# FFN gate and up of a decoder trunk: two tiles at a time as 2x2 blocks with seven block products, the fourteen low parts of a round on GpSimd

### What does this kernel compute?

```python
x = x + y.astype(x.dtype)
h = rmsnorm(x, w['norm_ffn'][i])
f = (jax.nn.silu(h @ w['ffn_w_gate'][i]) * (h @ w['ffn_w_up'][i])) @ w['ffn_w_down'][i]
x = x + f.astype(x.dtype)
```

### Which lines change?

Instead of taking gate and up as plain products, ten rounds per layer take two output tiles at a time as a product of 2x2 blocks: the weights split into halves of the 1024 inputs and into two output tiles, the activations into halves of the inputs and halves of the tokens (288 each). Seven products of block sums (the Strassen-Winograd form) replace eight block products, for gate and for up, so a round has fourteen operands of 512 columns. Eight sums of weight blocks per round (`sums`) are made by VectorE; four sums of activation blocks (`T1` to `T4`) are made once per layer. Four products are kept apart and joined with ScalarE copies (`q`, `s`, `v`) and VectorE additions (`u2`, `c22`, `c21`). The high parts of all operands are made by ScalarE, the low parts of all fourteen by GpSimd (`BY_VECTOR` is empty), in a ring of seven buffers. The two first output tiles of each layer stay plain. The FFN width is cut into chunks of 8, 8 and 6 tiles, with 3, 4 and 3 rounds; after each chunk its share of the down product is added to `x`. The loops of the FFN are unrolled.

```diff
+WIDTHS = (8, 8, 6)
+ROUNDS = (3, 4, 3)
+RING, PLAIN_OPERANDS, DOWN_OPERANDS = 7, 8, 2 * KT
+PRODUCTS = ("P1g", "P6g", "P7g", "P1u", "P6u", "P7u", "P5g", "P2g", "P5u", "P2u", "P3g", "P4g", "P3u", "P4u")
+BY_VECTOR = ()
...
+        def operand_hi(act, layer, op):
+
+            operand_there(act, layer, op)
+            if op >= RING:
+                act.wait_ge(f_mul, feed.n(layer, op - RING) + 1)
...
+            src = operand(layer, op)
+            nc.scalar.activation(ring_hi[:, feed.slot(layer, op), 0:src.shape[1]], src, ACT.Copy).then_inc(f_hi, 1)
+
+        def operand_lo(eng, layer, op):
+
+            src, r = operand(layer, op), feed.slot(layer, op)
+            n = src.shape[1]
+            eng.wait_ge(f_hi, feed.n(layer, op) + 1)
...
+            for a in range(0, n, 2 * P):
+                piece = slice(a, min(a + 2 * P, n))
+                ins = nc.gpsimd.tensor_tensor(ring_lo[:, r, piece], src[:, piece], ring_hi[:, r, piece].bitcast(F32),
+                                              ALU.subtract)
+            ins.then_inc(f_low[0], 1)
...
+                    for pos in ((0, 7), (2, 11), (3, 9), (5, 13))[s]:
+                        operand_low(sp, layer, feed.round0[q] + pos)
+                    s_sum.wait(sp, layer * feed.rounds + q, ("S3g", "S3u")[s // 2])
...
+                for r in range(ROUNDS[c]):
+                    col = 2 * P * (q + 1)
+                    for s in (0, 2, 1, 3):
+                        given_back(s, q - 1 if r else None, c - 1, plain=q == 0)
+                        fetch(s, KT, wcol((wg, wu)[s // 2], col + s % 2 * P))
...
+            def times(op, out, m_hi, m_lo, start=False, stop=False):
+
+                r = take(op)
+                for j in range(KT // 2):
+                    w1, w2 = ring_hi[:, r, j * P:(j + 1) * P], ring_lo[:, r, j * P:(j + 1) * P]
+                    for n, (w, mv) in enumerate(((w1, m_hi), (w1, m_lo), (w2, m_hi))):
+                        ins = nc.tensor.matmul(out, w, mv[:, j, :], start=start and j == 0 and n == 0,
+                                               stop=stop and j == KT // 2 - 1 and n == 2, skip_group_check=True)
+                ins.then_inc(f_mul, 1)
...
+            def strassen(q):
+                at, now = feed.round0[q], layer * feed.rounds + q
+                for b in range(2):
+                    pair_given_back(q, b)
+                    times(at + 3 * b, first_half(b), b11_hi, b11_lo, start=True)
...
+                    times(at + 3 * b + 1, second_half(b), t_hi[:, 1], t_lo[:, 1], start=True)
...
+                    times(at + 3 * b + 2, apart(b), t_hi[:, 2], t_lo[:, 2], start=True)
+                for b in range(2):
...
+                    r_act.wait(pe, now, ("sg", "su")[b])
+                    times(at + 6 + 2 * b, second_half(b), t_hi[:, 0], t_lo[:, 0])
+                    times(at + 7 + 2 * b, first_half(b), b21_hi, b21_lo, stop=True)
+                for b in range(2):
+                    r_act.wait(pe, now, ("vg", "vu")[b])
+                    times(at + 10 + 2 * b, second_half(b), b22_hi, b22_lo, stop=True)
+                    r_dve.wait(pe, now, ("c22g", "c22u")[b])
...
+                    times(at + 11 + 2 * b, apart(b), t_hi[:, 3], t_lo[:, 3], stop=True)
...
+            own(14, feed.down0[-1] + 8)
...
+            def sums(q, b):
+
+                now, unit_ = layer * feed.rounds + q, feed.unit_round(q)
+                for s in (2 * b, 2 * b + 1):
+                    dve.wait_ge(f_raw[s], feed.landed(layer, unit_))
...
+                a11, a12 = raw[:, 2 * b, 0:512], raw[:, 2 * b, 512:1024]
+                a21, a22 = raw[:, 2 * b + 1, 0:512], raw[:, 2 * b + 1, 512:1024]
+                for name, out, one, other, op in (("S1", w_sum[:, b, 0, :], a21, a22, ALU.add),
+                                                  ("S2", w_sum[:, b, 1, :], w_sum[:, b, 0, :], a11, ALU.subtract),
+                                                  ("S4", w_sum[:, b, 2, :], a12, w_sum[:, b, 1, :], ALU.subtract),
+                                                  ("S3", a21, a11, a21, ALU.subtract)):
+                    s_sum.done(nc.vector.tensor_tensor(out, one, other, op), name + "gu"[b])
+                    s_sum.wait(dve, now, name + "gu"[b])
...
+                for b in range(2):
+                    after((1, 4)[b])
+                    r_act.wait(dve, now, "q" + "gu"[b])
+                    step(nc.vector.tensor_tensor(f_s[:, b, :], f_q[:, b, :], acc[:, b, 1, 0:HALF], ALU.add),
+                         ("u2g", "u2u")[b])
+                r_act.wait(dve, now, "vg")
+                step(nc.vector.tensor_tensor(f_g[:, 1, HALF:T], f_q[:, 0, :], apart(0), ALU.add), "c22g")
+                r_act.wait(dve, now, "vu")
+                step(nc.vector.tensor_tensor(value(t + 1)[:, HALF:T], f_q[:, 1, :], apart(1), ALU.add), "c22u")
+                if more:
+                    sums(q + 1, 0)
+                after(10)
+                step(nc.vector.tensor_tensor(f_g[:, 0, :], pair_view(0), n_rs[:, :], ALU.mult), "fg1")
+                after(11)
+                r_act.wait(dve, now, "sg")
+                step(nc.vector.tensor_tensor(f_g[:, 1, 0:HALF], f_s[:, 0, :], apart(0), ALU.add), "c21g")
+                step(nc.vector.tensor_tensor(f_g[:, 1, :], f_g[:, 1, :], n_rs[:, :], ALU.mult), "fg2")
+                if more:
+                    sums(q + 1, 1)
+                for n in range(2):
+                    r_act.wait(dve, now, f"silu{n + 1}")
+                    step(nc.vector.tensor_tensor(f_g[:, n, :], f_g[:, n, :], n_rs[:, :], ALU.mult), f"n{n + 1}")
+                after(12)
+                step(nc.vector.tensor_tensor(value(t), pair_view(1), f_g[:, 0, :], ALU.mult), "h1")
+                after(13)
+                r_act.wait(dve, now, "su")
+                step(nc.vector.tensor_tensor(value(t + 1)[:, 0:HALF], f_s[:, 1, :], apart(1), ALU.add), "c21u")
+                step(nc.vector.tensor_tensor(value(t + 1), value(t + 1), f_g[:, 1, :], ALU.mult), "h2")
+                for n in range(2):
+                    r_act.wait(dve, now, f"hh{n + 1}")
+                    step(h_low(t + n), f"lo{n + 1}")
```

More of the change, by code:

```diff
@@ L91, in marks @@
         _, raw, _, pair = PHASES[phase]
-        return len(raw) if phase[:4] == "down" else len(pair)
+        return len(pair)
     def unit_mark(self, phase, j):
@@ L98, in sum_mark @@
     def sum_mark(self, phase, n):
-        return 3 * n + 2 if phase[:4] == "down" else n
+        return n
     def split_free(self, phase, i, j, again=False):
@@ L142, in drained, with __init__, n, low @@
         return i * pair.count(pair[n]) + self.pair0[phase][pair[n]] + pair[:n].count(pair[n])
+WIDTHS = (8, 8, 6)
[3 more added lines that the diff above has]
+BY_VECTOR = ()
+RING_AT = (6, 4)
+PLAIN_RAW = ((3, 0, 1, 2), (0, 1, 2, 3))
+DOWN_ORDER = ((0, 0), (1, 0), (0, 1), (1, 1)) + tuple((m, half) for m in range(2, KT) for half in range(2))
+class Feed:
+    def __init__(self):
+        self.round0, self.down0, self.chunk = [], [], []
+        at = PLAIN_OPERANDS
+        low = [0] * PLAIN_OPERANDS
+        for c, rounds in enumerate(ROUNDS):
+            for _ in range(rounds):
+                self.round0.append(at)
+                self.chunk.append(c)
+                low += [int(n in BY_VECTOR) for n in range(len(PRODUCTS))]
+                at += len(PRODUCTS)
+            self.down0.append(at)
+            low += [half if c == len(WIDTHS) - 1 else 0 for _, half in DOWN_ORDER]
+            at += DOWN_OPERANDS
+        self.total, self.on_vector = at, low
+        self.rounds, self.units = sum(ROUNDS), 1 + sum(ROUNDS) + 2 * len(WIDTHS)
+        assert at % RING == 0
+    def n(self, layer, op):
+        return layer * self.total + op
+    def low(self, layer, op):
+        mine = self.on_vector[op]
+        whole = sum(self.on_vector) if mine else self.total - sum(self.on_vector)
+        return mine, layer * whole + sum(v == mine for v in self.on_vector[:op + 1])
+    def slot(self, layer, op):
+        return (RING_AT[layer] + op) % RING
+    def first_round(self, q):
+        return q == 0 or self.chunk[q] != self.chunk[q - 1]
+    def last_round(self, q):
+        return q == self.rounds - 1 or self.chunk[q] != self.chunk[q + 1]
+    def unit_round(self, q):
+        return 1 + q + 2 * self.chunk[q]
+    def unit_down(self, c, m):
+        return 1 + sum(ROUNDS[:c + 1]) + 2 * c + m // 4
+    def down(self, c, m, half):
+        return self.down0[c] + DOWN_ORDER.index((m, half))
+    def landed(self, layer, unit):
+        return 16 * (layer * self.units + unit + 1)
+    def added(self, layer, c, m):
+        return (layer * len(WIDTHS) + c) * KT + m + 1
@@ L257, in build @@
         raw = sb(ctx, "raw", [4, KT * P])
-        w_hi = sb(ctx, "w_hi", [3, KT * P], F32R)
-        w_lo = sb(ctx, "w_lo", [3, KT * P], F32R)
+        ring_hi = sb(ctx, "ring_hi", [RING, KT * P // 2], F32R)
+        ring_lo = sb(ctx, "ring_lo", [RING, KT * P // 2], F32R)
```

(168 more changed lines are left out.)

318 lines of the change are left out of this document (275 added, 43 removed).

### Where does the old version spend its time?

The page is one execution under the profiler, slowest core; times in us unless marked ns, Lnnn a source line. Parts: engine busy times, 40 slices in busy tenths (PEclk is TensorE's granted clock), DMA queues, the critical chain, the costliest instruction groups (busy, mean ns, idle before and its releaser), DMA issues.

```text
span 1870.2 us, 33790 instructions
## 1 busy us (share of the span) xinstructions
PE 1806.0 (97%) x13307; PEld 1749.2 (94%) x13307; DVE 674.9 (36%) x1011; ACT 614.8 (33%) x818; POOL 847.2 (45%) x1055
## 2 busy tenths in 40 slices
PE   8999999988999999999999999999989999999997
PEld 6898989987999999999999999999989999999996
DVE  3446454555222222002354356345445222221002
ACT  4625252434322222114343333324344222222122
POOL 3534444355445445447343344344335454444443
PEclk9999999998999999999999999999999999999998
DMA  5113121211322222233342344134232322222231
GB/s 153 46 42 83 36 80 45 69 46 36 91 79 79 87 81 76 82 86 95 95 120 73 92 130 118 57 120 119 70 100 81 90 79 79 87 81 79 76 90 54
DMA packets 254286, 153.27 MB, mean 82 GB/s; under 512 B 5136, under 2 KB 246549, under 8 KB 254240
## 3 DMA queue, kind: packets, MB, share of 16 engines
q1 hardware_dynamic: 239888, 140.25, 26.0%
q10 hardware_dynamic: 14352, 12.39, 2.0%
HBM read 138.26 MB, written 14.36 MB: 82 GB/s over the span
## 4 chain that ended last, share of the span: by engine, by line
PE 51%; issue 15%; POOL 10%; DVE 2%; ACT 1%; DMA 0%; POOLq 0%; DVEq 0%; ACTq 0%
PE acc L466 49%; POOL w_lo L458 9%; PE mx L1641 1%; PE mx L986 1%; DVE xn_lo L573 0%; DVE yT L618 0%; POOL n_ss L597 0%; DMA out<-y_out 0%; DVE x L632 0%; POOL kdm L1098 0%; DVE y_out L1636 0%; ACT w_hi L450 0%; PE mx L540 0%; DVE n_sq L1477 0%; ACT kq L982 0%
## 5 line engine op out<-in xcount | busy, mean ns | idle before, releaser
L458 POOL TENSOR_TENSOR w_lo<-raw,w_hi 128x256 fp32r<-128x256 f32 x932 | 718.8, 802 | 929.5 <-ACT w_hi L450 929.5
L466 PE MATMUL acc<-xn_hi,w_hi 128*128 128x288 f32 x2608 | 582.4, 305 | 11.8 <-POOL w_lo L458 7.5
L466 PE MATMUL acc<-xn_hi,w_lo 128*128 128x288 f32 x2608 | 561.2, 297 | 0.0
L466 PE MATMUL acc<-xn_lo,w_hi 128*128 128x288 f32 x2608 | 560.4, 297 | 0.0
L466 PEld LDWEIGHTS acc<-xn_hi,w_hi 128*128 128x128 f32 x2608 | 421.6, 190 | 27.5 <-issue 20.9
L450 ACT ACTIVATE w_hi<-raw 128x1024 fp32r<-128x1024 f32 (+1 forms) x237 | 246.5, 1042 | 540.0 <-PE acc L466 533.8
L466 PEld LDWEIGHTS acc<-xn_hi,w_lo 128*128 128x128 f32 x2608 | 422.7, 190 | 0.0
L466 PEld LDWEIGHTS acc<-xn_lo,w_hi 128*128 128x128 f32 x2608 | 422.2, 190 | 0.0
L632 DVE TENSOR_TENSOR x<-acc,x 128x576 f32<-128x576 f32 (+1 forms) x112 | 84.7, 756 | 280.4 <-PE acc L466 278.2
L466 PE MATMUL acc<-h_hi,w_hi 128*128 128x288 f32 x704 | 151.6, 297 | 0.6 <-POOL w_lo L458 0.6
L466 PE MATMUL acc<-h_lo,w_hi 128*128 128x288 f32 x704 | 151.4, 296 | 0.0
(11 more groups left out here) (331 smaller groups left out, 1901.0 us busy)
## 6 DMA issues: line engine op xcount, KB each, us to landing
raw<-in_odd_w_in SPq DMA_DIRECT2D x48, 512.0 KB, 3.8
raw<-in_ffn_w_gate SPq DMA_DIRECT2D x44, 512.0 KB, 3.7
raw<-in_ffn_w_up SPq DMA_DIRECT2D x44, 512.0 KB, 3.7
raw<-in_ffn_w_down SPq DMA_DIRECT2D x32, 512.0 KB, 3.7
raw<-in_even_w_in SPq DMA_DIRECT2D x29, 512.0 KB, 3.9
r_s<-in_state_ret SPq DMA_DIRECT2D x8, 1024.0 KB, 5.6
raw<-in_odd_w_out SPq DMA_DIRECT2D x16, 512.0 KB, 3.8
out<-r_s ACTq DMA_DIRECT2D x8, 1024.0 KB, 4.5
```

What stands on the lines that cost most here:

```text
L458: ins = nc.gpsimd.tensor_tensor(w_lo[:, d, piece], raw[:, s, piece], w_hi[:, d, piece].bitcast(F32), ALU.subtract)
L466: ins = nc.tensor.matmul(out, w, mv[:, tokens], start=first and n == 0, stop=last and n == 2)
```

### How fast was the old version?

| what | value |
|---|---|
| median of 3 runs | 1868.95 us (1867.68 to 1872.65) |
| the profiled execution's own time | 1872.05 us |
| its span (first to last instruction) | 1870.2 us |
| TensorE matmul busy | 1806.0 us (97%), 13307 matmuls |
| GpSimd busy | 847.2 us (45%) |
| VectorE busy | 674.9 us (36%) |
| ScalarE busy | 614.8 us (33%) |
| mean granted TensorE clock | 0.981 |

### What was expected?

GpSimd's low parts, slowed by VectorE, were taken to bound a round at 28.2 us against 25.6. Runs of +7, -3 and -5 us per layer gave -2 for both, hand-overs +9: sum +7, so 1876 us, range 1846 to 1902.

### Did it help?

Slower: a run takes 2.1% more time than it did.

The changed kernel takes 1910.41 us (median of 4 runs, 1906.5 to 1910.48), the kernel before 1869.81 us beside it: 1.0211 times as long, 95% interval 1.0192 to 1.023. That is 40.6 us slower, and above the range of the prediction.

A forecast was written before the change was run, and what follows sets the result against it.

The forecast's parts named there:

- TensorE does not wait before, and its work falls to 22.4 us a round: Gate and up: TensorE never waits before; a round needs 168 matmuls, 22.4 us against 25.6; 64 us could be had.
- a round of 28.2 us: Each round: GpSimd 19.8 us undisturbed, 7.8 lost to VectorE's two-input operations, about 0.6 for single raw buffers; 25.6 before.
- the blocks of down give some back: Down blocks: TensorE is slower there, GpSimd starts later runs seven operands ahead; second run -3 us, third -5 us per layer.
- the first run, +7 us: First run of rounds in a layer, with the building of the token sums: 7 us longer than before.
- forecast of -1 us: One layer's three runs of rounds taken together: first +7, second -3, third -5 us; both layers -2 us.
- The allowance of 9 us for hand-overs: Hand-overs in the rounds: an estimated 0.45 us a round, 20 times, +9 us.

The follow-up runs named there:

- the fastest: Changed kernel with block sums taking their second input from PSUM and a second buffer for the second gate tile: 1867.76 us, 0.9973 of the kernel before.

### Why was the prediction wrong?

**The cause of the 40.6 us.** VectorE's operations with both inputs in SBUF and GpSimd's low parts hold each other up, inside a closed chain in which the load of the next round's weights, the block sums, VectorE's program and the low parts wait for one another. So rounds of the same run (the three or four rounds between two blocks of the down product) follow each other every 27.6 us, where the same output (two gate and two up tiles) took 25.6 us before and TensorE needs 22.4 us. With the second input of the eight block sums taken from PSUM, and nothing else changed, the kernel took 1872.1 us, 38 us less than the changed kernel; the kernel before, run beside it, took 1872.5 us. That run also shortens the chain by what the sums no longer lose in it, so the 38 us are the price of this contention with all that hangs on it, not of the lengthened operations alone. They are not all that the change lost: TensorE's work fell by 64 us and the time rose by 40.6, so some 105 us went into waits, the lower clock and the rest. Opening the chain alone (a second buffer for one weight tile: 1908.5 us) or taking three of 28 GpSimd pieces a round away alone (1911.4 us) won 7 and 1 us in the two stretches from the FFN norm's logarithm to the last down matmul; both at once won 27 us there and gave 1880.7 us.

**Right: TensorE does not wait before, and its work falls to 22.4 us a round.** Twenty rounds of 24 matmuls fewer, at 133 ns, are 64 us, and they are gone from the trace: 12827 matmuls against 13307.

**Right in size, half right in mechanism: a round of 28.2 us.** The prediction let GpSimd lose 0.59 us for every 0.76 us of VectorE's two-input operations and came to 27.6 us of GpSimd work plus 0.6 us of waiting for the raw slot. Measured: 27.6 us from one load of the second gate tile to the next, in the first layer's first run. But GpSimd is not busy all the time in it (it idles 2.0 and 1.9 us), and VectorE loses too: 1.11 us for a sum that takes 0.69 us alone. The two clear each other's way only when one of them waits, so a wait that is taken out comes back as a longer operation: with ScalarE's first rounding moved ahead, GpSimd's wait of 1.9 us went and two operands took 2.46 and 1.94 us in place of 1.4 (1906.7 us).

**Wrong, the step that failed: "the blocks of down give some back".** GpSimd goes into the second and third run of rounds seven operands ahead, and the prediction let this lead carry the run: -3 and -5 us against the kernel before. Four rounds at 28.2 in place of 25.6 us would be +10.4, so the -3 credits the lead, with the missing sums of the last round, with 13.4 us. Measured in the first layer, from the end of one down block (its start and 51.2 us) to the start of the next: the second run 735.84 - 630.99 = 104.9 us against 4 x 25.6 = 102.4, so +2.5 and not -3; the third 862.76 - 787.04 = 75.7 us against 76.8, so -1.1 and not -5. Four rounds of 27.6 us would be 110.4, so the lead and the missing sums were worth 5.5 us there. TensorE's waits for the PSUM pair of "up" at the three boundaries of the second run, in its timeline (start, us, what, in brackets the wait):

```profile
659.77 0.40 PE L908 MATMUL acc<-xn_hi,ring_hi 128*128 128x288 f32 x1 [1.66 <-DVE h_raw L1222]
...
687.69 0.61 PE L908 MATMUL acc<-xn_hi,ring_hi 128*128 128x288 f32 x1 [4.02 <-DVE h_raw L1222]
...
715.30 0.61 PE L908 MATMUL acc<-xn_hi,ring_hi 128*128 128x288 f32 x1 [3.66 <-DVE h_raw L1222]
```

The first boundary costs 1.7 us, but from there the closed chain sets the pace: 27.9 and 27.6 us. Behind the first boundary nothing of the lead is left to see. The likely reason, argued and not tried, is that each load waits for low parts of the round before, so that the chain starts anew in every round.

**Wrong in size: the first run, +7 us.** From the first FFN matmul (458.87 us) to the first down block (579.79 us) it took 120.9 us. Before, gate and up of this layer ran from 459.8 (not from about 490) to 742.3 us: eleven pairs of tiles at 25.6 us and 0.9 us for the norm's sum. Four pairs and that sum are 103.3 us, so the first run is +17.6 us. TensorE stands for 8.8 us before the first round: the operation that empties its PSUM pair stands in VectorE's program behind block sums that wait 4.93 us for a load, and behind the low parts of the token sums. This wait stayed in every experiment (8.1 us in the fastest; 3.4 us in the second layer of the changed kernel), so it is not shown what it is worth. Of the 20 us by which the three runs of the first layer missed their forecast of -1 us, 10.6 lie in the first run and 9.4 in the other two.

**Left out: TensorE's clock.** The prediction has no term for it. After waits of 3.4 to 4.0 us at the boundaries, matmuls ran at the lower of its two levels (granted clock 0.50, 1.2 GHz) for 3 to 6 us. Just after a wait of 3.66 us, 24 matmuls took 6.1 us in place of 3.2. Adding up the first layer's FFN from its first matmul: 32.0 us of matmuls saved, 37.9 us of waits over 0.25 us, and 11.8 us left over, together +17.7 us. Matmuls filled 21.7 us at the granted clock of 0.50, which doubles their time, so an estimate of 10.9 of the 11.8 us is the clock. The second FFN, from the norm's logarithm on, is 14.8 us longer than before. The allowance of 9 us for hand-overs covered some of this by luck, not by reason.

**Not settled.** Of the 38.0 us between the two profiled executions, 30.4 lie in the two stretches from the FFN norm's logarithm to the last down matmul, and 7.6 us outside them. Of these, 6.4 us lie between the first layer's last down matmul and the second norm's logarithm, and in every experiment this stretch was 5.6 us or more above the kernel before, with the sums from PSUM too. TensorE has three waits in it that were not there before: 1.31 us for VectorE's addition to `x`, and 0.64 and 3.15 us for GpSimd's sums of squares. The low parts that GpSimd makes ahead of the last addition are a likely reason for the last, and that was not tried.

### What carries over to other kernels?

Before giving one engine more work, add up the operations of VectorE with two SBUF inputs and those of GpSimd in the same stretch as if they ran one after the other, and compare the sum with TensorE's time there: here 19.8 and 10.0 us stood against 22.4, and the round took 27.6; with the eight sums reading PSUM, 19.8 and 4.6 us, and rounds behind the first of a run followed each other every 25.3 to 26.7 us. So the sum is a warning and not a forecast. When a stretch is held by a closed chain and by such a shared resource at the same length, an experiment that relieves one can show next to nothing (7 and 1 us here, against 27 for both); relieve both at once before a cause is ruled out. A lead won in one stage pays once (5.5 us in a run of four rounds here), not in every round behind it, when the buffers tie each round to the one before.

### What did the runs show of the hardware that was not expected?

A two-input operation of VectorE that starts while GpSimd works through a queue of pieces can stay shut out over several of them: with a second buffer for one weight tile, 4.96 us for a sum of 0.69 us, while GpSimd ran six further pieces of 0.7 us each at full speed; with the sums reading PSUM besides, 3.94 us for a 576-wide operation that takes 0.79 us elsewhere. In the changed kernel no sum was held longer than 1.3 us: there the two took turns, at 1.11 us for a sum and 4.26 us for four pieces, and so they did elsewhere in the kernel with the second buffer. The Trainium skill ("SBUF — State Buffer", section "SBUF: two separate sides") says that whichever of the two starts first gets the shared pair of ports for the whole instruction and the other fully blocks; the measured block went on over six instructions, and the measurement decides. What decides between taking turns and being shut out, no run here shows.
